# Adding the last expert pass's outputs by TensorE instead of by a scatter to memory, with three of nine final multiplications on ScalarE and GpSimd

## The edit

The last pass's 128 rows no longer go to memory. Its zeroed rows are written to `y2_d` early in the expert loop from Y[1]. Its tokens' gates, which go out to memory and come back by a gather ahead of pass 9, make nine gated one-hot matrices (one for each token tile, passes 9 to 17, on VectorE). In the last pass TensorE adds, in PSUM and for each of nine tiles, x2 (by the identity) and the last pass's rows (by the one-hot matrix): four multiplications with 512 columns per tile. VectorE's first addition takes x2 from there. The order at the end becomes mm2(20), the overflow branch, mm1(21), turn_h(21), x2 of the first tile, mm2(21), x2 of the second, then the tiles. `y_all` now waits for the scatter of pass 20 and not of pass 21. The 8-row tile comes fifth. For tiles 2, 4 and 6 of this order ScalarE scales the sum and GpSimd multiplies by the norm's weights; VectorE does neither.

```diff
+            cp(last_idx, table[:, NQ - 1:NQ])
...
+    hot = [const[:, at:at + P] for at in (C_LV + 6 * P, C_LV + 7 * P, C_SUF, C_ONES, C_NST, C_M32 + P, C_M64, C_RANK + P)]
+    hot.append(const[:, C_LEAD:C_LEAD + NS])
+    place_f, gate_s = const[:, C_LEAD + NS:C_LEAD + NS + NTT], const[:, C_LEAD + 24:C_LEAD + 25]
+    G_QUAD = 9
+    sums_at = [psum[:, D * n:D * n + D] for n in (0, 2, 1, 3)]
+    sequence = list(range(4)) + [NT] + list(range(4, NT))
...
+    def overflow_pe(pe):
+        mm, tr = nc.tensor.matmul, nc.tensor.transpose
+
+        def body(i):
+            reach(pe, "o_x", i * 16 + 16)
+            x = X[0].rearrange("p (t c) -> p c t", c=KC)
+            for c in range(KC):
+                ins = tr(bank[6 + c // 4][:, (c % 4) * P:(c % 4 + 1) * P], x[:, c, :], ident)
+            ins.then_inc(step("o_xT_mm"), 1)
+            reach(pe, "o_xT", i + 1)
+            reach(pe, "o_weights", i * 48 + 48)
+            for j in range(4):
+                for c in range(KC):
+                    ins = mm(bank[2][:, j * P:(j + 1) * P], w13[1][:, j // 2, c, (j % 2) * P:(j % 2 + 1) * P],
+                             xT[SOON][:, c, :], start=(c == 0), stop=(c == KC - 1))
+            ins.then_inc(step("o_mm1"), 1)
+            reach(pe, "o_h", i + 1)
+            for b in range(2):
+                for c in range(2):
+                    ins = mm(bank[6 + b][:, :], hT[0][:, c * P:(c + 1) * P],
+                             spare_2[:, c, 512 * b:512 * b + 512], start=(c == 0), stop=(c == 1))
+            ins.then_inc(step("o_mm2"), 1)
+
+        pe.sem_inc(step("o_mm2"), 1)
+        further(pe, body)
...
+    def y_free(q):
+
+        return 16 * (q // NX) + 16 * (q % NX)
...
+            if q == G_QUAD:
+                reach(pool, "gates_out", 48)
+                reach(pool, "hot", 1)
+                hold(pool)
+                pool.indirect_dma_start(gate_s, None, gate_d, bass.IndirectOffsetOnAxis(ap=last_idx, axis=0),
+                                        bounds_check=2 * N_ROWS - 1, oob_is_err=False).then_inc(step("xg_in1"), 16)
...
-        pool.wait_ge(lasting["rows_stored"], 32)
+        outputs_stored(pool)
+        pool.wait_ge(trunk_step("once_pe"), late["positions_made"])
+        nc.gpsimd.memset(Y[1], 0.0).then_inc(trunk_step("pool_const"), 1)
+        pool.wait_ge(trunk_step("pool_const"), 6)
         for q in range(NX, AHEAD):
             gather(q)
-        for q in range(NQ):
+        for q in range(NQ - 1):
             if q + AHEAD < NQ:
                 gather(q + AHEAD)
+            if not q:
+                hold(pool)
+                pool.indirect_dma_start(y2_d, bass.IndirectOffsetOnAxis(ap=last_idx, axis=0), Y[1], None,
+                                        bounds_check=2 * N_ROWS - 1, oob_is_err=False).then_inc(step("y_out1"), 16)
             if q:
                 scatter(q - 1)
-        scatter(NQ - 1)
+        scatter(NQ - 2)
         for b in range(NX):
-            reach(pool, f"y_out{b}", 16 * ((NQ + NX - 1 - b) // NX))
+            reach(pool, f"y_out{b}", y_free(NQ - b))
+        overflow_pool(pool)
...
         for q in range(SOON, NQ):
+            if q == NQ - 1:
+                put_y(q - 1)
+                overflow_act(act)
             silu(q)
-            put_y(q - 1)
+            if q < NQ - 1:
+                put_y(q - 1)
             if q + 2 < NQ:
                 put_xT(q + 2)
+            if q == SOON + 3:
+                reach(act, "gates", 1)
+                for n, at in ((NT - 1, 0), (1, NT - 1), (1, NT)):
+                    count = NS if at == NT - 1 else P
+                    first = 2 * FIRST_ROW[SLOT_TILE[at]]
+                    act.dma_start(gate_d[first:first + 2 * n * count, :].rearrange("(t p k) o -> p t (k o)", t=n, k=2),
+                                  gate_v[0:count, at:at + n, :], allow_slow_non_contiguous=True).then_inc(step("gates_out"), 16)
         put_y(NQ - 1)
...
+        def last_hot(q):
+            if q == SOON + 2:
+                then(v.tensor_copy(place_f[:, 0:1], tokens[:, NQ - 1:NQ]))
+                for n in range(NTT - 1, -1, -1):
+                    ins = v.tensor_scalar(place_f[:, n:n + 1], place_f[:, 0:1], -float(ROWS[n].start), None, ALU.add)
+                then(ins)
+                v.memset(gate_s, 0.0).then_inc(step("hot"), 1)
+            if q == G_QUAD:
+                reach(dve, "xg_in1", x_in(q))
+            if 0 <= q - G_QUAD < NTT:
+                n = q - G_QUAD
+                w = NS if n == NT else P
+                v.scalar_tensor_tensor(hot[n][:, 0:w], iota[:, 0:w], place_f[:, n:n + 1], gate_s.to_broadcast([P, w]),
+                                       ALU.is_equal, ALU.mult).then_inc(step("hot"), 1)
...
         for q in range(SOON, NQ):
             if q + AHEAD < NQ:
                 indices(q + AHEAD)
+            if q == NQ - 1:
+                put_y(q - 1)
+                overflow_dve(dve)
             silu(q)
-            out_rows(q)
-            put_y(q - 1)
+            if q < NQ - 1:
+                out_rows(q)
+                put_y(q - 1)
             put_hT(q)
             if q + 2 < NQ:
                 put_xT(q + 2)
                 overflow_table()
             if q == SOON + 2:
                 gates()
+            last_hot(q)
...
+        def residual(n):
+            if not n:
+                after(pe, "xT_a", NQ - 1)
+                after(pe, "xT_b", NQ - 1)
+                reach(pe, "r_soon", 64)
+            elif n == 1:
+                after(pe, "y_a", NQ - 2)
+                after(pe, "y_b", NQ - 2)
+            else:
+                reach(pe, "r_in", 16 * (NTT - 4))
+            R = slice(0, NS if sequence[n] == NT else P)
+            for b in range(2):
+                ins = mm(sums_at[n % 4][R, 512 * b:512 * b + 512], ident[R, R], x2[sequence[n]][R, 512 * b:512 * b + 512],
+                         start=True, stop=False, skip_group_check=True)
+            ins.then_inc(step("x2_mm"), 1)
...
-        for q in range(SOON, NQ):
+        for q in range(SOON, NQ - 1):
             mm1(q)
             mm2(q - 1)
             turn_h(q)
             if q + 2 < NQ:
                 transposes(q + 2)
+        mm2(NQ - 2)
+        overflow_pe(pe)
+        mm1(NQ - 1)
+        turn_h(NQ - 1)
+        residual(0)
         mm2(NQ - 1)
...
+        residual(1)
+        for n, t in enumerate(sequence):
+            if n >= 2:
+                if n >= 4:
+                    reach(pe, "f_half", n - 3)
+                residual(n)
+            elif not n:
+                reach(pe, "hot", 1 + NTT)
+                reach(pe, "y_a", NQ)
+                reach(pe, "y_b", NQ)
+            R = slice(0, NS if t == NT else P)
             for b in range(2):
+                ins = mm(sums_at[n % 4][R, 512 * b:512 * b + 512], hot[t][:, R], Y[1][:, 512 * b:512 * b + 512],
+                         start=False, stop=True, skip_group_check=True)
+            ins.then_inc(step("t_mm"), 1)
...
+    SHARED = (2, 4, 6)
+    by_pool = [n in SHARED for n in range(NTT)]
+
+    def out_ready(eng, n):
+
+        reach(eng, "f_last" if by_pool[n] else "f_out", by_pool[:n + 1].count(by_pool[n]))
...
+            if t == 4:
+                reach(sp, "mm1", NQ)
             load_y(t)
...
+            if by_pool[n]:
+                reach(act, "f_rs", 3 * n + 3)
+                a(tot[u][R, :], tot[u][R, :], ACT.Copy, scale=st[:, 2:3]).then_inc(step("f_scaled"), 1)
...
+            reach(dve, "t_mm", n + 1)
             half = X[n % 2]
-            v.scalar_tensor_tensor(half[R, :], y2[t][R, 0:D], gate[R, 2 * slot_of(t):2 * slot_of(t) + 1], x2[t][R, :],
+            v.scalar_tensor_tensor(half[R, :], y2[t][R, 0:D], gate[R, 2 * slot_of(t):2 * slot_of(t) + 1], sums_at[n % 4][R, :],
...
-            if n:
+            if n and not by_pool[n - 1]:
                 normed(n - 1)
         normed(NTT - 1)
...
+    @block.gpsimd
+    def _(pool):
+        for n in SHARED:
+            t, u = sequence[n], n % 3
+            R = slice(0, count[t])
+            reach(pool, "f_scaled", SHARED.index(n) + 1)
+            if n >= 3:
+                reach(pool, f"f_stored{u}", 16 * (n // 3))
+            nc.gpsimd.tensor_tensor(fo[u][R, :], tot[u][R, :], fg[R, :], ALU.mult).then_inc(step("f_last"), 1)
```

More of the change, by code:

```diff
@@ L2368, in expert_signals @@
             ("DMA", "s_tail", 16 * 2, "o_weights"),
+            ("DVE", "la hk", NTT, "gates hot"),
+            ("PE", "vn_mm o2_mm", NT, "x2_mm t_mm"),
+            ("DMA", "preloaded preloaded_b", 96, "r_soon gates_out"),
+            ("ACT", "beta", NTT, "f_scaled"),
+            ("POOL", "kd", NT, "f_last"),
             ("POOL DMA", "xg_in0 y_out0", 16 * ((NQ + NX - 1) // NX), "o_x o_stored")):
@@ L2371, in expert_signals @@
             signals[now] = (was, value)
-    rows_in = [f"y2_in{t}_{k}" for t in range(NTT) for k in range(2)]
-    for b in range(NB):
+    rows_in = [f"y2_in{t}_{k}" for t in [NT] + list(range(NT)) for k in range(2)]
```

(117 more changed lines are left out.)

41 lines of the change are left out of this document (22 added, 19 removed).

## What the kernel has to compute

```python
x = x + concatenate([o_gla, o_dn, o_hgrn]) @ w_out          # "x2" in the kernel
h2 = rms_norm(x, norm2_g)                                   # 1032 rows of 1024
gate = top1_of_4_groups * top2_of_8_experts_in_it           # two experts per token, 32 in all
for e in range(32):                                         # d_ff 256 per expert
    h = silu(h2 @ w1[e]) * (h2 @ w3[e]) * gate[:, e]
    x = x + h @ w2[e]
y = rms_norm(x, final_norm_g)
```

## Where the time went without the edit

| | before |
|---|---|
| median of 3 runs (lowest to highest) | 1374.29 us (1371.38 to 1377.69) |
| the profiled execution's own time, its span | 1375.35 us, 1373.5 us |
| PE, PEld, DVE, ACT, POOL busy | 90%, 69%, 47%, 29%, 34% |
| chain that ended last, by engine | PE 75%, DVE 8%, DMA 7%, issue 4%, SPq 2%, ACT 2% |
| 1300 to 1314 us: PE busy, granted clock | 14.00 us, 1.00 |
| 1327 to 1334 us: PE, DVE, ACT busy | 0.00 us each |
| 1334 to 1345 us: DVE busy, granted clock | 10.64 of 11.00 us, 0.50 |
| last multiplication (L2929): start, length | 1367.19 us, 1.28 us |

### Profiler output for the unedited kernel

How to read it: one execution, slowest core, us unless ns; L and a number is a source line. 1 busy time by engine, 2 the same in 40 slices (tenths; PEclk the granted TensorE clock), 3 DMA queues, 4 the chain that set the end, 5 groups by cost and what they waited for, 6 DMA issues and landing times.

```text
span 1373.5 us, 32115 instructions
## 1 busy us (share of the span) xinstructions
PE 1241.5 (90%) x13648; PEld 948.9 (69%) x13648; DVE 646.0 (47%) x1458; ACT 393.7 (29%) x828; POOL 471.6 (34%) x396
## 2 busy tenths in 40 slices
PE   7988899989999999999999999987989999898850
PEld 6878689879978987987997897876874333333310
DVE  2848854245246235525624625456665422212128
ACT  2234134225223423422522342232202112211113
POOL 1615682263236237325423624724210121111100
PEclk9999999999999999999999999996689999999985
DMA  8896636934843873693485275269076999999967
GB/s 261 277 245 191 207 110 217 285 102 159 275 154 109 249 246 109 205 289 110 156 272 160 94 253 166 68 200 76 20 315 253 398 418 416 416 416 416 390 226 316
DMA packets 218007, 317.28 MB, mean 231 GB/s; under 512 B 15476, under 2 KB 188224, under 8 KB 209272
## 3 DMA queue, kind: packets, MB, share of 16 engines
q1 hardware_dynamic: 205256, 277.42, 60.2%
q10 hardware_dynamic: 6272, 20.88, 4.7%
q0 software_dynamic: 6336, 16.92, 3.2%
HBM read 294.93 MB, written 26.48 MB: 234 GB/s over the span
## 4 chain that ended last, share of the span: by engine, by line
PE 75%; DVE 8%; DMA 7%; issue 4%; SPq 2%; ACT 2%; POOL 0%; POOLq 0%; DVEq 0%; ACTq 0%
PE psum L1929 20%; PE psum L1925 9%; PE psum L2707 8%; PE psum L2257 7%; PE psum L2118 4%; PE psum L2730 4%; DMA arena<-in_exp_w 4%; PE psum L1869 3%; DMA y_d<-arena 2%; PE psum L1887 2%; PE psum L2044 2%; PE psum L2046 1%; DVE arena L1494 1%; PE psum L2164 1%; DMA arena<-y_d 1%
## 5 line engine op out<-in xcount | busy, mean ns | idle before, releaser
L1929 PE MATMUL psum<-arena 128*128 128x256 f32 (+3 forms) x1536 | 310.7, 356 | 3.3 <-issue 3.3
L1929 PEld LDWEIGHTS psum<-arena 128*128 128x128 f32 x1536 | 254.5, 194 | 32.6 <-issue 4.0
L2707 PE MATMUL psum<-arena 128*64 128x512 f32 (+1 forms) x800 | 164.9, 630 | 14.4 <-DMA arena<-in_exp_w 13.7
L1925 PE MATMUL psum<-arena 128*128 128x128 f32 x1152 | 140.1, 282 | 3.6 <-DVE arena L1327 3.6
L1925 PEld LDWEIGHTS psum<-arena 128*128 128x128 f32 x1152 | 135.8, 197 | 6.4 <-issue 5.8
L1494 DVE COPY_PREDICATED arena<-arena,psum 128x128 f32<-128x128 int32 x280 | 85.3, 305 | 111.7 <-PE psum L2118 104.7
L2707 PEld LDWEIGHTS psum<-arena 128*64 128x64 f32 (+1 forms) x800 | 50.7, 137 | 111.8 <-issue 108.8
L880 POOL TENSOR_TENSOR arena<-arena 128x768 f32<-128x768 f32 (+1 forms) x32 | 59.1, 1848 | 194.8 <-ACT arena L1120 194.8
L2257 PE MATMUL psum<-arena 128*128 128x256 f32 x512 | 116.5, 386 | 1.1 <-ACT arena L1203 1.1
L2257 PEld LDWEIGHTS psum<-arena 128*128 128x128 f32 x512 | 97.9, 194 | 14.7 <-ACT arena L1203 1.5
L2508 POOL DMA_INDIRECT y_d<-arena x22 | 22.0, 1002 | 209.3 <-DVE arena L2631 209.0
(11 more groups left out here) (427 smaller groups left out, 2027.4 us busy)
## 6 DMA issues: line engine op xcount, KB each, us to landing
arena<-in_w_in SPq DMA_DIRECT2D x96, 1024.0 KB, 6.0
arena<-in_exp_w SPq DMA_DIRECT2D x96, 1024.0 KB, 18.2
arena<-in_w_out SPq DMA_DIRECT2D x32, 1024.0 KB, 5.7
arena<-in_w_in SPq DMA_DIRECT2D x24, 512.0 KB, 5.2
arena<-y_d SPq DMA_DIRECT2D x16, 512.0 KB, 11.7
arena<-in_x_prompt ACTq DMA_DIRECT2D x15, 512.0 KB, 6.1
arena<-in_w_in SPq DMA_DIRECT2D x8, 576.0 KB, 4.3
arena<-in_w_in SPq DMA_DIRECT2D x8, 560.0 KB, 4.1
```

What stands on the lines that cost most here:

```text
L1925: ins = mm(b[:, j * P:(j + 1) * P], w[:, c, j * P:(j + 1) * P], hT[:, c, :], start=(c == 0), stop=(c == KC - 1))
L1929: ins = mm(b[:, 0:n], hT[:, c, :], w[:, c, 0:n], start=(c == 0), stop=(c == KC - 1))
L2707: ins = mm(bank[2 + q % 2][at:at + width, :].rearrange("p (m n) -> p m n", m=2), xT[q][:, c, at:at + width], w13[n % NB][:, :, c, :], star ...
```

## A guess before measuring

The weight stream was taken to bound the expert loop and VectorE the end. The terms +1.1 - 2.1 + 1.3 + 0.5 gave +0.8 us, about the same time: 1374 us, range 1367 to 1382.

## Measured

About level: a run takes 0.46% more time than it did.

| | before | after |
|---|---|---|
| median, lowest to highest (20 runs each) | 1374.32 us, 1368.09 to 1380.46 | 1381.87 us, 1373.21 to 1386.22 |
| ratio to before, 95% interval | | 1.0046 (1.003 to 1.0062) |
| the profiled execution's own time, its span | 1375.35, 1373.5 us | 1381.09, 1379.2 us |
| PE, DVE, ACT, POOL busy | 90, 47, 29, 34% | 92, 47, 29, 35% |

A forecast was written before the change was run, and what follows sets the result against it.

The forecast's parts named there:

- The new traffic in the loop: Expert loop: 0.5 MB more of zero rows, 1.3 us at 417 GB/s, and the gates' small packets perhaps 0.5 us.
- The slower case that was named: First passes and overflow branch: zero write, GpSimd waits and TensorE stalls, together 10 us, 1384 us; slower by over 0.5%: 0.21.
- TensorE waiting 24.66 us for weights: Expert loop: bound by the weight stream, with the DMA engines at a share of 1.02 and 417 GB/s.
- The end: After the loop: first addition 1.1 us later, then 0.26 us less per tile over eight tiles, -2.1 us.
- full-width multiplications: Tiles at the end: one with 512 columns takes 0.87 us, a tile's four take 3.45 us on TensorE.
- the branch, put at 1 us: Before mm1(21): the overflow branch costs TensorE about 1 us, an estimate.
- the moved multiplications: Tiles at the end: three fewer on VectorE, which then needs about 3.3 us per tile against TensorE's 3.45 us.

## Looking back

### Why the prediction was wrong

The main cause: GpSimd waits 21.3 us for the gates' write and holds up the gathers behind it, so TensorE pauses 11.6 us, frees no weight buffers, and a loop that is bound by the weight stream loses transfer time. Moving the gather of the gates two passes later took 5.0 us off the changed kernel's median on the same chip (1384.31 to 1379.33 us; by the means 4.1 us, give or take 3.4 us) and 6.7 us off its expert loop (247.08 to 240.34 us). Writing the gates in 136 packets instead of 1,032 gave 1375.21 us (1.0004 of before, 0.9982 to 1.0027) and a loop of 238.2 us. One experiment does not confirm it: the same wait added to the kernel before took 1.0002 of before (0.9978 to 1.0026), where 1.005 to 1.008 had been expected.

The time was forecast at 1374 us, about the same as before, and came out 7.5 us longer. That it still fell just inside the range of 1367 to 1382 us says nothing for the mechanism.

Point by point:

- **The new traffic in the loop was put at 1.3 us for the zero rows and 0.5 us for the gates' small packets: this step failed.** It priced both by their share of the bandwidth and left out who waits for them to land. The gates' share of the bandwidth was indeed nothing that shows: the same write added to the kernel before, waited for only ahead of pass 17, left the loop at 236.9 us (236.5 before) and the time at 0.9986 (0.996 to 1.0012). But the write took over 20 us to land beside a saturated weight stream, GpSimd began to wait for it 0.1 us after its last part was issued, and the wait stands on the queue that also issues the gathers. Loop measured: +9.8 us in the profiled execution, +10.6 us in a second one, against +1.8 us forecast.
- **The zero rows cost a wait as well.** In this kernel VectorE may write the output row numbers of pass 1 only once the zero rows' write has landed. It waited 1.88 us for that, and TensorE 1.89 us behind it, where before it had waited 0.88 us:

```profile
1055.15 1.01 POOL L2658 DMA_INDIRECT y_d<-arena  x1 [0.31 <-issue]
...
1059.07 0.15 DVE L2789 COPY arena<-arena 128x1 int32<-128x1 int32 x1 [1.88 <-DMA y_d<-arena]
...
1061.04 1.13 PE L2882 MATMUL psum<-arena 128*128 128x128 f32 x8 [1.89 <-DVE arena L2794]
```

All seven traces with the zero rows have this wait of VectorE, of 1.9 to 3.7 us, and TensorE's turning of the rows behind it starts 1.1 to 3.0 us later in the loop than before. No trace of the kernel before, with or without the gates' write, has it.

- **The slower case that was named** (the zero rows and new waits of GpSimd hold up the first passes, which release weight buffers, and the branch for overflowing rows stalls TensorE; 10 us in all, 1384 us) was the right kind of event, and its time is near the measured one by luck: at the first passes the trace has about 1 us, the branch cost nothing visible, and the large pause came at pass 9, from the gates.
- **The loop was read as TensorE waiting 24.66 us for weights.** That is how long the last weight transfer on the chain took. TensorE waited 3.5 us there and 13.7 us for weights in the whole kernel, in a loop of 236.5 us, so it had far less slack than the 24.66 us suggest.
- **A wait in front of other waits is not free.** The 11.6 us came ahead of waits for weights that had been 13.7 us in all, and these became only 4.0 us shorter, because the slack was TensorE's and not the transfers'. In the 105 us from 1100 us on, the stream fell from 416, 415 and 418 GB/s to 391, 361 and 336. With the gather moved it was 400, 418 and 418. When the same wait was added to the kernel before, TensorE's gap was 8.3 us and the loop 4.6 us longer. The time there shows no loss: its ratio to before was 1.0002 (0.9978 to 1.0026; the interval leaves room for a loss of 3.6 us), and it was 2.7 us, give or take 3.5 us, above the kernel with the late wait.
- **The end was forecast at -1.0 us** (first addition 1.1 us later, then 3.45 us per tile on TensorE instead of 3.71 us on VectorE). Some pieces held: full-width multiplications took 1.72 us for a pair, and the branch, put at 1 us, cost TensorE nothing visible. In the first trace the first addition came at nearly the same distance (59.8 against 60.0 us), and the end took 1.7 us less. But that was one of two cases. In the other five traces with this end, the first multiplications behind a 2.8 us pause of TensorE ran at half clock, and from the start of pass 19's first multiplications to VectorE's last one the end took as long as before: 79.48 us in the second trace of the changed kernel, 79.54 us before, 77.85 us in the first. The gain was then 0.1 us, so in five of six traces the end gave back next to nothing.
- **That the moved multiplications unload VectorE to 3.3 us per tile, so that TensorE sets the pace,** was too good: GpSimd's multiplication took 2.92 us and made the addition beside it 2.08 us long instead of 1.28 us. VectorE ran almost without a gap, so it limited this stretch at least as much as TensorE did (PE, PEld, DVE busy in columns 1 to 3 behind the length of the window):

```profile
1345.00:1364.00 19.00, 19.00 (x45) 7.17 (x44) 18.79 (x15) 11.12 (x26) 5.84 (x2) 1.00 0.90 346
```

With all nine multiplications on VectorE the end was 1.2 us longer, not 3.8 us.

Half clock (1.2 instead of 2.4 GHz), as the windows of the changed kernel's second trace show it after a pause of 2.78 us. The granted clock is the number ahead of the DMA share; 0.60 over 4 us means that four fifths of them ran at half clock:

```profile
1331.00:1334.00 3.00, 0.52 (x3) 0.47 (x4) 1.06 (x4) 1.25 (x3) 0.00 (x0) 1.00 0.71 281
1334.00:1338.00 4.00, 4.00 (x8) 0.91 (x8) 0.39 (x1) 0.00 (x0) 0.00 (x0) 0.60 0.76 205
1338.00:1345.00 7.00, 7.00 (x24) 2.79 (x21) 1.05 (x2) 0.60 (x1) 0.00 (x0) 0.99 1.02 367
```

The first trace, after a pause of 2.79 us:

```profile
1334.00:1338.00 4.00, 4.00 (x17) 1.24 (x18) 0.41 (x1) 0.41 (x1) 0.00 (x0) 1.00 0.95 353
```

What stays open: without the long wait the kernel is still at 1.0004 to 1.0036 of before in the three variants with the same end, with loops 1.6 to 3.8 us longer, and in a fourth, with all multiplications on VectorE, at 1.0019 with a loop 6.0 us longer. The zero rows (the wait above, and 0.5 MB, 1.3 us at 417 GB/s) and GpSimd's other new work are the candidates; neither was taken away alone. Nor do the runs show exactly how a loss of 9.8 us in the loop's trace shrinks to a median of 7.5 us, and the wait's 6.7 to 8.2 us in the traces to 5.0 us or less in the medians. Executions differ by several us, two traces of the same loop by 2.9 us, and one trace is one execution.

### What to carry to other kernels

A small transfer with many tiny packets is priced by its latency under load (here over 20 us for 8 KB), not by its bytes: issue it early and wait for it late, and never put the wait on a queue that other work stands behind. A transfer on the chain that ended last is not the wait of the engine behind it: read that wait from the engine's own row. Slack of the compute engine is no slack of the stage where the transfers set the pace: a pause that keeps buffers from coming free costs transfer time even if the engine would have waited later. When an idle gap is filled with new work on another engine, sum the whole path of that engine first; here TensorE's new work took up the gap, and the end gained 0.1 to 1.7 us of the 7 us that VectorE had been idle.

### What the runs showed of the hardware

- 1,032 packets of 8 bytes, from ScalarE's queue, took over 20 us to land while the DMA engines were at a share of 1.00 to 1.02; 136 packets with the same bytes had landed about 8 us after they were issued. The Trainium skill, "DMA: Bandwidth & Descriptors", section on queues, rings and completion order, says that a DMA engine takes turns between the queues that have work, a packet at a time. That fits a write whose time grows with its packets and not its bytes; no run here shows the turns themselves.
- Issuing six such transfers in a row held ScalarE's queue for 18.19 us, where three took 1.30 us.
- A VectorE addition with both tensors in SBUF took 2.07 to 2.09 us beside a GpSimd multiplication instead of 1.28 us, while one with an operand in PSUM kept its 1.26 to 1.28 us. The Trainium skill, "SBUF — State Buffer", section on SBUF's two separate sides, says that GpSimd and a VectorE operation with two SBUF inputs lock each other out of a shared port for a whole instruction. The trace agrees to within 0.2 us: the addition that started at 1355.05 us ended at 1357.14 us, which is 1.28 us of work begun 0.2 us ahead of the end of GpSimd's at 1356.06 us.
- TensorE's granted clock fell to 0.60 over 4 us behind a pause of 2.78 us in one trace, and stayed at 1.00 behind one of 2.79 us in another, with the same instructions. From the pause to VectorE's first addition it took 11.16 us in the one and 9.51 us in the other, so the difference is worth 1.6 us at the end.
